# Reordering the first token tiles and their loads in an eight-core attention and short-convolution block

## The edit

- The halo tile moves from place 4 to place 6 of the fronts. The two small first loads go to ScalarE's queue, so x loads are issued first on SyncE's.
- The four quarters of the key and value weights are loaded after x tiles 0, 1, 2 and 2 have landed (before: all after tile 1). The first two convolution weights are issued after the last of them, the second one also after front 5's power.
- The copies of the broadcast gain go from ScalarE to VectorE; ScalarE squares the first tiles earlier, and for f from 2 to 7 it squares tile f+2 right behind its copy of tile f+1.
- TensorE's order over the first tiles is new, and identity products whose result is not read (`keep_busy`) stand ahead of fronts 0, 1 and 4.
- The gains for the other half's key and value weights wait for quarters of the last own projection instead of for all of it.
- Some filler in the first and last attention block moves, and the last tile's final scaling is split: the multiplication by the final gain comes ahead of the reciprocal root, and the rest is shared between VectorE and ScalarE.

The diff, cut to its core:

```diff
...
 NOT = OWN // 128
 NKT = S // 128
 NFR = NKT + 1
...
 CONV_AT = {slot: n for n, slot in enumerate(CONV)}
 NCONV = len(CONV)
 
-S1_COUNT = {4: 1, 5: 1, 17: 2, 18: 2, 19: 2}
+S1_COUNT = {3: 1, 4: 1, 17: 2, 18: 2, 19: 2}
 S1_COUNT.update({f: 1 for f in list(range(8, 17)) + list(range(20, NFR))})
...
 XT_AT = {8: (0,), 9: (1,), 10: (2,), 11: (3,), 12: (4,), 13: (5,), 15: (6,), 16: (8, 9), 17: (7,)}
 XT_AT.update({t + 12: (t,) for t in range(10, NOT)})
 SQ_AT = {17: (17,), 18: (18, 19)}
@@ -82,7 +82,7 @@
...
     n = NSEG[k] * 8
     if k == NBLK - 1:
-        return 0 if s == 0 else min(n, 3 + s)
+        return min(n, s + 1) if s else 0
     return 0 if s == 0 else 4 + (n - 4) * (s - 1) // (NST - 1)
...
 
@@ -108,7 +108,7 @@
...
@@ -381,10 +383,12 @@
                     sp.wait_ge(v_wg, f - NOT + 1)
                 elif f != HALO and t > 3:
                     sp.wait_ge(v_hn, front_of(t - 4 if t <= 6 else t - 3) + 1)
+                if f == 4:
+                    sp.wait_ge(d_wkv[1], 16)
                 if f == 5:
-                    sp.wait_ge(d_wkv[1], 16)
-                if f == 6:
-                    sp.wait_ge(d_wkv[3], 16)
+                    sp.wait_ge(d_wkv[2], 16)
+                if f == 7:
+                    wait_x(sp, 5)
...
-            sp.dma_start(out=GROW[0], in_=grow_d).then_inc(d_gb, 16)
-            sp.dma_start(out=IDF, in_=ident_d).then_inc(d_id, 16)
-            for f in range(5):
+            for f in range(4):
                 load_x(f)
+            load_x(HALO)
             for dst, src in ((GQ[:, :], gq_d), (GK, gk_d), (CONVW, convw_d), (CONVB, convb_d)):
                 sp.dma_start(out=dst, in_=src).then_inc(d_const, 16)
+            load_tabk(0)
             sp.dma_start(out=GCOL, in_=gcol_d).then_inc(d_gcol, 16)
-            for f in range(5, NFR):
+            for f in range(4, NFR):
+                if f == HALO:
...
-                if f == 6:
-                    load_tabk(0)
...
-            for db in range(4):
+            for db in (0, 2, 1, 3):
                 c = slice(db * 512, (db + 1) * 512)
-                sp.wait_ge(v_yo, t + db + 1)
+                if db < 2:
+                    sp.wait_ge(v_yo, t + db + 1)
+                else:
+                    sp.wait_ge(a_yo, db - 1)
...
                                             lhsT=IDENT[0:KC, kc:kc + 1].to_broadcast([KC, 128]), rhs=GPC[:, i, :],
                                             start=(i == 0), stop=(i == 2))
                     ins.then_inc(s_gb, 1)
+
+            def keep_busy(n):
+                for i in range(n):
+                    pe.matmul(out=PS[:, 7, 0:128], lhsT=IDENT[:, :], rhs=IDENT[:, :], start=True, stop=True)
...
                     ins = pe.matmul(out=PS[:, bank, :], lhsT=lhsT, rhs=WKV[:, kc, :],
                                     start=(kc == 0), stop=(kc == KC - 1))
+                    if t == NOT - 1 and kc in (3, 7, 11):
+                        ins.then_inc(s_kq, 1)
...
@@ -650,31 +663,42 @@
             pe.wait_ge(v_id, 1)
             pe.wait_ge(v_gp, 3)
             gain_rows()
+            keep_busy(36)
             front_transposes(0)
+            keep_busy(30)
             front_transposes(1)
+            front_transposes(2)
             kv_project(1, (0,))
-            front_transposes(2)
             kv_project(2, (0,))
-            kv_project(1, (1,))
-            kv_project(2, (1,))
-            kv_project(3, (0, 1))
             front_transposes(3)
+            kv_project(3, (0,))
             for i in range(1, 4):
+                kv_project(i, (1,))
+            kv_project(4, (0, 1))
+            for i in range(1, 5):
                 kv_project(i, (2,))
-            kv_project(4, (0, 1, 2))
-            front_transposes(4)
             for i in range(1, 5):
                 kv_project(i, (3,))
-            for f in range(4, NFR):
+            keep_busy(30)
+            front_transposes(4)
+            conv_project(0, range(KC))
+            kv_project(5)
+            front_transposes(5)
+            conv_project(1, range(KC))
+            kv_project(6)
+            front_transposes(6)
+            pe.wait_ge(v_ht, 7)
+            k_transposes(0, 5)
+            for f in range(6, NFR):
                 if f < NOT:
                     if f - 1 in S1_HALO:
                         pe.wait_ge(v_halo, S1_HALO[f - 1] + 1)
-                    if f >= 6 and f % 2 == 0:
+                    if f % 2 == 0:
                         pe.wait_ge(a_kt, (f - 6) // 2 + 1)
                     front_transposes(f + 1)
-                if f > 4 and f != NOT + 1:
+                if f > 6 and f != NOT + 1:
                     kv_project(f)
-                if f >= 5 and f % 2 == 1:
+                if f % 2 == 1:
...
             pe.wait_ge(v_gate, 1)
             scores(0)
             for k in range(NBLK):
+                first = 0 if k else 8
...
                         scores(e + 1)
-                    for hq in range(max(fill_upto(k, s), 0 if k else FIRST_HALVES), fill_upto(k, s + 1)):
+                    for hq in range(max(fill_upto(k, s), first if e else FIRST_HALVES),
+                                    max(fill_upto(k, s + 1), first)):
                         fill(k, *divmod(hq, 8))
                     values(e)
...
+            act.dma_start(out=GROW[0], in_=grow_d).then_inc(d_gb, 16)
+            act.dma_start(out=IDF, in_=ident_d).then_inc(d_id, 16)
             act.wait_ge(d_gb, 16)
             act.activation(out=SQJ[0:KC, 0:128], in_=GROW[0], func=AF.Square).then_inc(a_warm, 1)
             act.wait_ge(a_warm, 1)
-            front_square(0)
-            for b in range(4):
-                act.wait_ge(s_gb, b + 1)
-                act.copy(out=GB[:, b * 512:(b + 1) * 512], in_=PS[:, b, :]).then_inc(a_gb, 1)
-            front_square(1)
-            front_square(2)
+            for f in range(3):
+                front_square(f)
             front_copy(0)
+            front_square(3)
+            front_copy(1)
             for f in range(NFR):
                 if f - 1 in S1_HALO:
                     halo_evict(S1_HALO[f - 1], 4)
                 for n in s1_slots(f - 1):
                     conv_evict(n)
-                if f < NOT:
+                if 1 <= f < NOT:
                     front_copy(f + 1)
-                if f >= 3 and f % 2 == 1:
+                if 2 <= f <= 7:
+                    front_square(f + 2)
+                if f == 2:
+                    v_copy(0)
+                    k_squares(0)
+                if f >= 5 and f % 2 == 1:
                     v_copy((f - 3) // 2)
                     k_squares((f - 3) // 2)
-                if f + 3 <= NOT:
+                if 7 <= f <= NOT - 3:
...
+            act.wait_ge(p_opow, NOT)
+            act.wait_ge(v_xg, 4)
+            for db in (2, 3):
+                c = slice(db * 512, (db + 1) * 512)
+                act.activation(out=XO[(NOT - 1) % 3][:, c], in_=XO[(NOT - 1) % 3][:, c], func=AF.Copy,
+                               scale=RL[:, 7:8]).then_inc(a_yo, 1)
...
                 if c == 0:
                     dve.wait_ge(d_gcol, 16)
+                if c < 3:
+                    dve.wait_ge(s_kq, c + 1)
+                else:
                     dve.wait_ge(s_kv, NOT)
...
             dve.wait_ge(d_id, 16)
             dve.tensor_copy(out=IDENT[:, :], in_=IDF).then_inc(v_id, 1)
+            for b in range(4):
+                dve.wait_ge(s_gb, b + 1)
+                ch(dve.tensor_copy(out=GB[:, b * 512:(b + 1) * 512], in_=PS[:, b, :]))
+            ch_wait()
             front_ms(0)
             front_scale(0)
-            front_copy(0)
-            front_ms(1)
-            front_scale(1)
-            for f in range(NFR):
+            for f in range(1, 4):
+                front_ms(f)
+                front_scale(f)
+                front_copy(f - 1)
+            for f in range(2, NFR):
+                if f < 8:
+                    front_copy(f + 1)
...
                     halo_evict(S1_HALO[f - 1], 4, 2)
                 for n in s1_slots(f - 1):
                     conv_evict(n)
-                if f < NOT:
+                if 8 <= f < NOT:
                     front_copy(f + 1)
...
-                if f >= 3 and f % 2 == 1:
+                if f == 2:
+                    qk_ms(0)
+                    k_post(0)
+                if f >= 5 and f % 2 == 1:
                     qk_ms((f - 3) // 2)
-                if f >= 4 and f % 2 == 0:
+                if f >= 6 and f % 2 == 0:
                     k_post((f - 4) // 2)
...
+                if db >= 1:
+                    c = slice((db - 1) * 512, db * 512)
+                    dve.tensor_tensor(out=xo[:, c], in0=xo[:, c], in1=GFIN[:, c], op=ALU.mult).then_inc(v_xg, 1)
...
                               op0=ALU.add, op1=ALU.mult).then_inc(v_oms, 1)
+            dve.tensor_tensor(out=xo[:, 1536:2048], in0=xo[:, 1536:2048], in1=GFIN[:, 1536:2048],
+                              op=ALU.mult).then_inc(v_xg, 1)
```

(60 more changed lines are left out.)

## The computation

```python
hn = rmsnorm(x, norm_in)
q, k, v, g_attn, cb, cc, cx, g_conv = split(hn @ w_in)     # 1024,256,256,1024 and 4 x 1024 columns
attn = gqa_attention(rope(rmsnorm(q)), rope(rmsnorm(k)), v) * silu(g_attn)   # 8 q heads, 2 kv heads, d 128
conv = cb * conv3(cc * cx) * silu(g_conv)                   # depthwise over positions, width 3
h = x + concat(attn, conv) @ w_out
y = rmsnorm(h, norm_final)
```

## The kernel as it stood

| | before |
|---|---|
| median of 3 runs | 1549.41 us (1548.54 to 1549.85) |
| profiled execution, its own time | 1551.53 us |
| its span, slowest core; range of the eight | 1550.0 us; 1539.2 to 1550.0 |
| TensorE busy | 1497.8 us (97%) |
| ScalarE, VectorE, GpSimd busy | 806.5, 547.9, 122.3 us |
| chain that ended last: TensorE, DMA, VectorE, issue | 92%, 3%, 2%, 2% |

### One profiled run, no edit

How to read it: one execution, slowest core, us unless ns; L and a number is a source line. 1 busy time by engine, 2 the same in 40 slices (tenths; PEclk the granted TensorE clock), 3 DMA queues, 4 the chain that set the end, 5 groups by cost and what they waited for, 6 DMA issues and landing times.

```text
span 1550.0 us, 34955 instructions; the slowest of 8 cores (1539.2 to 1550.0 us)
## 1 busy us (share of the span) xinstructions
PE 1497.8 (97%) x13457; PEld 960.2 (62%) x13696; DVE 547.9 (35%) x1179; ACT 806.5 (52%) x1167; POOL 122.3 (8%) x188
## 2 busy tenths in 40 slices
PE   5899999999999999999999999999999999999997
PEld 3445444666676776777767777677776776444443
DVE  4576435413322243223322242123421333233333
ACT  4553453455666566666666666656666567111111
POOL 1111122000000000000000100000000011000000
PEclk9999999999999999999999999999999999999999
DMA  9778988012011211201201421120120138344332
GB/s 213 211 197 191 257 205 203 20 22 47 10 22 24 54 22 22 49 10 41 48 9 22 78 54 22 22 49 11 41 49 9 22 61 163 132 156 163 149 150 109
DMA packets 30437, 129.39 MB, mean 83 GB/s; under 512 B 3762, under 2 KB 6210, under 8 KB 21570
## 3 DMA queue, kind: packets, MB, share of 16 engines
q0 software_dynamic: 12096, 44.05, 17.0%
q1 hardware_dynamic: 18180, 83.09, 15.6%
HBM read 154.39 MB, written 16.78 MB: 110 GB/s over the span
## 4 chain that ended last, share of the span: by engine, by line
PE 92%; DMA 3%; DVE 2%; issue 2%; ACT 0%; POOL 0%; DVEq 0%; SPq 0%; POOLq 0%; ACTq 0%
PE PS L559 27%; PE PS L592 15%; PE PS L534 15%; PE PS L744 14%; PE PS L579 14%; PE PS L505 5%; DMA MIX<-wkv 2%; DMA MIX<-x_own 2%; DVE MIX L952 1%; PE PS L471 1%; PE PS L528 0%; PE PS L521 0%; PE PS L566 0%; DVE MIX L968 0%; ACT PG L889 0%
## 5 line engine op out<-in xcount | busy, mean ns | idle before, releaser
L889 ACT ACTIVATE PG<-PS,SMALL 128x1024 bf16<-128x1024 f32 x512 | 570.1, 1114 | 374.7 <-PE PS L579 374.1
L559 PE MATMUL PS<-HN,WR 128*128 128x512 bf16 x1751 | 438.9, 379 | 2.5
L592 PE MATMUL PS<-V,PG 128*128 128x129 bf16 x4096 | 316.7, 220 | 1.9 <-ACT PG L889 1.8
L592 PEld LDWEIGHTS PS<-V,PG 128*128 128x128 bf16 x4096 | 267.1, 98 | 80.2 <-issue 3.8
L559 PEld LDWEIGHTS PS<-HN,WR 128*128 128x128 bf16 x1792 | 171.4, 98 | 191.9
L534 PEld LDWEIGHTS PS<-WQA,HN 128*128 128x128 bf16 x4096 | 245.9, 98 | 44.6
L534 PE MATMUL PS<-WQA,HN 128*128 128x128 bf16 x4096 | 264.6, 219 | 0.0
L744 PE MATMUL PS<-HN,MIX 128*128 128x512 bf16 x754 | 175.0, 379 | 0.7
L579 PE MATMUL PS<-OGQ,KT 128*128 128x512 bf16 x435 | 135.7, 379 | 4.0
L579 PE MATMUL PS<-QT,KT 128*128 128x512 bf16 x433 | 135.1, 379 | 4.2
L744 PEld LDWEIGHTS PS<-HN,MIX 128*128 128x128 bf16 x768 | 75.1, 98 | 90.6
(11 more groups left out here) (136 smaller groups left out, 1189.5 us busy)
## 6 DMA issues: line engine op xcount, KB each, us to landing
WR<-wcv POOLq DMA_DIRECT2D x28, 512.0 KB, 5.2
MIX<-x_oth SPq DMA_DIRECT2D x11, 1024.0 KB, 10.4
MIX<-x_own SPq DMA_DIRECT2D x10, 1024.0 KB, 8.7
WQA<-x_own SPq DMA_DIRECT2D x10, 1024.0 KB, 6.8
TAB<-tabq SPq DMA_DIRECT2D x32, 256.0 KB, 3.1
PG<-x_own SPq DMA_DIRECT2D x6, 1024.0 KB, 4.8
HN<-wout POOLq DMA_DIRECT2D x12, 512.0 KB, 11.7
WR<-x_own SPq DMA_DIRECT2D x6, 1024.0 KB, 4.8
```

Source lines behind the costliest of these rows:

```text
L559: ins = pe.matmul(out=PS[:, conv_bank(n), :], lhsT=WC[w_home(wi)][:, kc, :], rhs=HN[:, b, kc, :], start=(kc == 0), stop=(kc == KC - 1))
L592: ins = pe.matmul(out=PS[:, 4 + qt // 2, (qt % 2) * 256:(qt % 2) * 256 + 129], lhsT=PT[e % 3][:, i, qt * 128:(qt + 1) * 128], rhs=V1[:, h ...
L889: act.activation(out=PT[e % 3], in_=PS[:, 2 * (e % 2):2 * (e % 2) + 2, :], func=AF.Exp, bias=NEGB, scale=1.0).then_inc(a_ex, 1)
```

## On the chip

Run time went up by 1.3%.

| | before | after |
|---|---|---|
| median of the runs | 1548.9 us | 1570.37 us |
| ratio after to before | | 1.0133 (95% interval 1.0117 to 1.0149) |
| profiled execution, its own time | 1551.53 us | 1570.37 us |
| span, slowest core; range of the eight | 1550.0; 1539.2 to 1550.0 us | 1568.8; 1562.4 to 1568.8 us |
| TensorE busy, slowest core | 1497.8 us | 1519.8 us |

The kernel became 1.33% slower, on every core.

The account below looks back on a forecast made before the run. TensorE was taken to bound the kernel after 85 us. Safe gains of 4.3 us less a front loss of about 3 us gave a 1.3 us gain: 1548.0 us, between 1543.0 and 1553.0.

Parts of the forecast that it names:

- three small gains of 4.3 us: Scaled key and value weights about 2.2 us, end scalings 1.32 us, moved filler perhaps 0.8 us; together about 4.3 us.
- a loss of 3 us in the front: First tiles: a head start of 7 to 9 us against two waits taking back 10 to 12 us.
- the two chains: Between fronts 6, 7 and 8: copy, square, power, scaling, handovers, 5 to 6.5 us each; with slow transposes 10 to 12 us.
- the head start of 7 to 9 us: Front: the wait ahead of front 6 removed and waits ahead of fronts 0 to 2 shortened, gaining 7 to 9 us.
- the wait of 5.45 us ahead of tile 5's front: TensorE's wait ahead of front 6, claimed removed because a key and value and a convolution projection now fill it.
- its slower side: Second convolution weight, issued only after front 5's power, also comes late: 1552.8 us; chance of slower 0.22.
- slow transposes: Transposes behind the waits at fronts 7 and 8 run slowly, 1.87 us; counted within the 10 to 12 us.
- The wait of 2.6 us for scaled key and value weights: TensorE's wait, claimed to mostly go because the gains start up to a projection earlier: about 2.2 us.
- the last scaling: At the end, two of four serial scalings go to ScalarE, taking off about 1.32 us.
- The filler: Filler moved in the first and last attention block, claimed to give perhaps 0.8 us.

## Afterwards

### Why the prediction was wrong

The prediction was 1548.0 us, a gain of 1.3 us, from three small gains of 4.3 us less a loss of 3 us in the front. Measured was 1570.37 us against 1548.9 (ratio 1.0133, 1.0117 to 1.0149).

**The main cause.** The new order of TensorE, ScalarE and VectorE over the first tiles made the loss. The kernel before with all of the changed loads and its own engine order took 1550.49 us, a ratio of 1.0004 (0.9994 to 1.0014), so the loads by themselves make none of it; and behind the third convolution projection core 3 takes as long as before (1465.4 and 1465.6 us). From the start of the first to that of the third convolution projection core 3 took 34.77 us before, 29.24 us with only the loads changed, and 51.03 us after the whole change. In that stretch TensorE waited 18.2 us after the change (3.15, 0.53, 5.21, 6.89 and 2.46), 6.9 us before (5.14 and 1.78) and 3.2 us with only the loads changed (1.40 and 1.78). The two long waits, 5.2 to 5.3 and 6.9 us, stand on all eight cores. Three things come together. Projections were pulled ahead of fronts 6, 7 and 8, so that only a transposition of keys is left between these. ScalarE squares a tile only behind its copy of the front ahead of it, so that the work on each tile fits wholly into TensorE's wait. And the second convolution projection now follows the first after one projection and one front, so that on core 3 its weight is wanted at 60.2 us; issued only after front 5's power, at 55.7 us (before: about 34), it came 3.15 us late. With only the loads changed it was issued late too, at 52.0 us on that core, but TensorE came to it only at 61.7 us and did not wait.

**Right: the two chains.** The prediction saw that fronts 7 and 8 would each wait for a chain of copy, square, power and scaling, 10 to 12 us in all; the waits were 5.21 and 6.89 us on core 3, 12.1 together, and much the same on every other core.

**Wrong: the head start of 7 to 9 us.** This is the step that failed most. It counted as gained the wait of 5.45 us ahead of tile 5's front and part of the waits ahead of fronts 0 to 2. On core 3 the first of these, 5.14 us there, did go; but the first convolution projection, which comes ahead of it, began not earlier but 6.9 us later (52.20 against 45.26 us). In place of the gain stands a loss of 1.8 us. That is about 10 of the 20.2 us by which the front came out worse than forecast (the third convolution projection began 23.2 us later on core 3, and 3 us were forecast). TensorE's waits ahead of the first convolution projection did not shrink (18.0 us against 17.0), and 7.7 us of identity products stand beside them, with 1.8 us less for transposes. The wait of 5.45 us had moreover been read from the slowest core: four cores had waited 3.7 to 5.5 us there, the other four 1.4 us or less.

The reasoning priced TensorE's waits one by one and took them as removed; it did not ask what else each of those instructions would wait for. The move of the two small loads to another queue was named in the diff and not priced: the identity landed 11.1 us after its issue instead of 2.1, and TensorE started at 13.15 us instead of 4.83. The first convolution weights were issued at 41.1 us instead of about 33.5. With the identity early again the changed kernel ran no faster (1570.04 us), and on its slowest core the first convolution projection waited 6.4 us for its weights. With the identity, the first two convolution weights and the squares of tiles 7 to 9 all early it took 1563.6 and 1565.1 us, no less than with the squares alone (1564.4 to 1564.9 us).

**Missed: the waits around the chains.** The prediction gave for its slower side the late second convolution weight, and 1552.8 us, without a sum behind that time. The weight did come late, 3.15 us on core 3, 1.1 to 2.2 us on five others, and in time on two; and front 9 waited another 2.46 us for the halo's product. The late start of TensorE by itself is no cost: with only the loads changed it starts at 13.70 us, and the wait ahead of tile 5's front falls from 5.14 to 1.40 us. In the kernel before, ScalarE had waited until 48.19 us for tile 5 to land; with only the loads changed it came to that tile at 50.44 us and found it there.

**Undersized: the slow clock behind the waits.** The prediction named slow transposes only. After the waits the granted clock was 0.50 of full between 78 and 88 us, the lower of the two levels, 1.2 GHz, and so also for matmuls: the second convolution projection took 5.30 us instead of 3.62, the projections behind fronts 8 and 9 took 4.66 and 5.23 instead of 3.62, and fronts 7 and 8 1.87 and 1.86 instead of 1.05. Together that is 6.0 us against 1.9 us before. The Trainium skill, page "TensorE: Matmul & The Clock Gate", section "What's actually happening", has idle time bring the array from 2.4 down to 1.2 GHz; the trace agrees (0.50 behind waits of 5.21 and 6.89 us). Waits (11.3 us more) and slow clock (4.1 us more) make 15.4 of the 16.3 us by which the stretch from the first to the third convolution projection grew (34.77 to 51.03). Some 0.5 us more are the halo's transposes, which the kernel before has ahead of that stretch. Against the kernel with only the loads changed, whose stretch has no slow matmuls, the same three terms (15.1, 6.0 and 0.5 us) make 21.6 of the 21.8 us.

**Wrong: the three safe gains of 4.3 us.** From the third convolution projection to the end of its span core 3 took 1465.4 us before and 1465.6 after. The wait of 2.6 us for scaled key and value weights was read from the slowest core, and was that core's alone: the other seven waited 0.9 us or less before the change. On that core the same stretch did get 3.7 us shorter (1469.1 to 1465.5 us), on the others it moved by 0.9 us less to 1.5 us more. At the end, the last scaling was done 4.4 us after the start of the last addition instead of 5.5, but the span of core 3 ended 10.1 us after it instead of 9.8: what the engines gained was lost between the last scaling and the end. The filler took waits of 1.8 us down to 0.5, and new ones of 0.5 and 0.3 to 0.5 us stand beside it, with 0.7 us ahead of a transposition of keys (0.5 us or none before).

**How far the parts are settled.** That the loss does not come without the new engine order, the halo's new place and the identity products among it, is shown; what that order would cost with the loads of before was not run. Its parts were not undone one by one with a sum that closes. With the squares of tiles 7 to 9 one place earlier the changed kernel took 1564.4 to 1564.9 us, 4 to 6 us less (ratio 1.0105, 1.0086 to 1.0125). With the first two convolution weights early it took about 5 us less, by one time of 1564.93 us. With tiles 5 to 9 squared two fronts ahead four of the eight cores came to 1555 to 1556 us, but the other four, whose convolution weights landed late, to 1564 to 1568. In both runs with earlier squares TensorE still waited 10.4 to 11.9 us on every core between the first and the third convolution projection, no longer for scaled tiles but mostly for VectorE's copies and for the work on keys: earlier squares take away only part of the waits. TensorE's own order was not put back alone, earlier squares two fronts ahead were not joined with early weights, and the identity products were not tried alone. On core 3 the transposes of fronts 0 and 1 took 1.05 us each behind the first two series of products where the kernel before has 1.87. The third series, 1.7 us, stood ahead of front 4, whose tile had been scaled since 43.6 us; on core 3 the convolution weights, landing at 52.1 us, covered it, but on cores 0, 5 and 7 TensorE did not wait for these weights, so there they did not.

### What to carry to other kernels

When an order is changed, write for each instruction of the bounding engine what it will wait for next, not only which wait goes: a wait that is taken away shows the one behind it. The question for a pipeline of tiles is whether the bounding engine has work of its own between two tiles that is as long as the chain that prepares the next; here 5 to 7 us were needed, and in the kernel before one projection of 3.6 us between two fronts, with squares begun a front earlier, covered it but for 1.78 us. A price taken from the slowest core's trace should be looked up on the others before it goes into a sum.

### What had not been expected of the hardware

A small load can be held up by large ones on another queue. The identity, 64 KB on ScalarE's queue, landed 10.0 to 11.6 us after its issue on the eight cores beside x loads of 1 MB issued from SyncE within the same 2 us, 10.5 to 12.1 us in the kernel before with only the loads changed, and 1.8 to 3.2 us when SyncE held its x loads until then. On core 3 tile 0 was squared from 7.09 us on and so had landed ahead of it. The Trainium skill, page "DMA: Bandwidth & Descriptors", section "Queues, rings and completion order", has each DMA engine take turns between the queues at the grain of packets; whether such turns make up the 11.1 us on core 3, no run shows. There ScalarE's queue moved 176 packets of 0.07 MB together in the first 14 us, and SyncE's 436 packets of 3.24 MB.

GpSimd's last power took 0.86 us instead of 0.55 in both cores looked at, beside VectorE's multiplication by the final gain, which the change puts there.
